# Prompt attention: probabilities turned by VectorE in 32 x 32 blocks, value products in tiles of 32 rows and 64 columns

### Which function is being tuned?

```python
def block(i):                                  # 128 queries, all keys up to them
    p_cmp = where(cvalid, softmax(q . ck * SCALE), 0)      # 31 compressed blocks
    o_cmp = einsum('bghqn,bngd->bqghd', p_cmp, cv)
    p_slc = softmax(where(smask, q_rot . k_sel * SCALE, NEG_INF))   # all 8 blocks are among the top 16
    o_slc = einsum('bghqk,bgqkd->bqghd', p_slc, v_sel)
    p_win = softmax(where(wmask, q_rot . wk * SCALE, NEG_INF))      # window 512 = the prompt
    o_win = einsum('bghqw,bwgd->bqghd', p_win, wv)
    return gates[..., 0:1] * o_cmp + gates[..., 1:2] * o_slc + gates[..., 2:3] * o_win
```

### What was edited?

The probabilities are turned by VectorE in blocks of 32 x 32 from PB to PT, without TensorE and PSUM. A block turned in this way stays on its own 32 partitions, so partition block n holds keys 32 j to 32 j + 31 for queries 32 n to 32 n + 31. The values must be on the same partitions for every j, so they are kept four times, rotated by 32 partitions each; the three copies are made by six DMAs from SBUF to SBUF. A product then takes 32 rows (n), 64 columns (e) and 128 moving elements (four heads of 32 queries); blocks above the diagonal are left out. Each n has a bank of M, in which two query tiles add up. The products of both jp are done together after the second, so their order is br, jp. The sums are drained at the end of a group of eight steps. PB, PT and the values take other places, so the load of four window keys and of out1's second slot, the low split of out1's first slot, and the samples' keys wait for the last products or sums.

```diff
-        (PB, PT, PTB), e = packed(h_at, ("PB", [P, 2, 4, SEQ], F32), ("PT", [P, 4, 512], F32), ("PTB", [P, 4, 512], F32))
-        assert e <= g_at
+        (PBA, PBB), pt_at = packed(h_at, ("PBA", [P, 4, SEQ], F32), ("PBB", [P, 4, 2 * P], F32))
+        assert pt_at + 20480 <= g_at
+        PT = {3: at("PT3", [P, 4, 2, 4 * P], F32, pt_at), 0: at("PT0", [P, 4, 2, P], F32, pt_at + 16384),
+              2: at("PT2", [P, 4, 2, 3 * P], F32, pt_at), 1: at("PT1", [P, 4, 2, 2 * P], F32, pt_at + 12288)}
...
+        VT = [VTK, at("VT1", [P, QT, 2, 256], F32, wc_at),
+              at("VT2", [P, QT, 2, 256], F32, wh_at + 2 * SLOT * 4 + S0["out1"] % 2 * SLOT * 4),
+              at("VT3", [P, QT, 2, 256], F32, wr_at + (S0["out1"] + 1) % 2 * SLOT * 4)]
...
-        STEPS = [(gp, i, jp, br) for gp in range(2) for two in ((3, 0), (2, 1)) for jp in range(2) for br in range(2)
+        STEPS = [(gp, i, jp, br) for gp in range(2) for two in ((3, 0), (2, 1)) for br in range(2) for jp in range(2)
                  for i in two]
...
+        def pair_no(g, n):
+
+            return 5 * g + n + 2
+
+        PV_ALL = pair_no(GROUPS - 1, 3)
+
+        def pv_before(hu):
+
+            g, x = hu // 8, hu % 8
+            if x >= 4:
+                return pair_no(g, x % 2)
+            return pair_no(g - 1, 3 if x else 2) if g else 0
...
+            turn_values(sp)
             load_out1(sp, 0)
-            load_out1(sp, 1)
...
+            sp.wait_ge(pv_done.sem, PV_ALL)
+            for n in range(4, NS):
+                cache(1, n, 0)
+            load_out1(sp, 1)
...
+        def turn_values(sp):
+
+            for b in range(1, 3):
+                q_wait_drained(sp, Q_OF["tok", QT - 1, b])
+            sp.wait_ge(cmp_done.sem, 2)
+            sp.wait_ge(tile_done.sem, U0["inq"] + 6)
+            slot_free(sp, S0["out1"] + 1)
+            for r in range(1, SUBS):
+                c = 32 * r
+                sp.dma_start(VT[r][0:P - c, :, :, :], VTK[c:P, :, :, :]).then_inc(d_vt, 16)
+                sp.dma_start(VT[r][P - c:P, :, :, :], VTK[0:c, :, :, :]).then_inc(d_vt, 16)
...
-            def turn(hu, q, kt):
-
-                gp, i, jp, br = STEPS[hu]
-                bank = q_bank(pe, q)
-                if kt is None:
-                    pe.wait_ge(c_ready.sem, gp + 1)
-                    for j in range(4):
-                        mm = pe.transpose(bank[0:2 * NC, j * P:(j + 1) * P],
-                                          TC[gp][:, i, 2 * j:2 * j + 2, :].rearrange("p e c -> p (e c)"), IDENT)
-                else:
-                    for x, (jj, e) in enumerate(HEADS):
-                        pe.wait_ge(p_ready.sem, 4 * hu + x + 1)
-                        y = 2 * e + jj
-                        mm = pe.transpose(bank[:, y * P:(y + 1) * P], PB[:, hu % 2, x, kt * P:(kt + 1) * P], IDENT)
-                q_fill.on(mm)
-
-            def pv(hu, q, kt):
-                gp, i, jp, br = STEPS[hu]
-                q_wait_drained(pe, q)
-                if kt is None:
-                    pv_done.on(pe.matmul(o_bank(hu), CVK[:, gp, :], pt_slot(q)[0:2 * NC, :],
-                                         start=True, stop=False))
-                else:
+            def cmp_values(g):
+                gp = g // 2
+                pe.wait_ge(c_turned.sem, gp + 1)
+                if g == 0:
+                    for q in (Q_CV, Q_CV + 1):
+                        q_wait_drained(pe, q)
+                two = slice(1, 3) if g % 2 else slice(0, QT, 3)
+                for n in range(SUBS):
                     for e in range(2):
-                        r = slice(e * HD, (e + 1) * HD)
-                        c = gp * P + e * HD
-                        mm = pe.matmul(M[r, 2 + hu % 2, jp * 256:(jp + 1) * 256], VTK[:, kt, br, c:c + HD],
-                                       pt_slot(q)[:, e * 256:(e + 1) * 256], start=False, stop=LAST[hu] and kt == i)
-                    pv_done.on(mm)
-
+                        mm = pe.matmul(M[e * HD:(e + 1) * HD, n, 0:2 * P], CVK[rows32(n), gp, e * HD:(e + 1) * HD],
+                                       TC[gp][rows32(n), two, :, :].rearrange("p i (j e) c -> p e i j c", e=2)[:, e],
+                                       start=True, stop=False)
+                pv_done.on(mm)
+
+            def values(hu):
+                gp, i, _, br = STEPS[hu]
+                pe.wait_ge(p_turned.sem, 2 * hu + 2)
+                for kt in range(i + 1):
+                    for j in range(SUBS):
+                        for n in range(j if kt == i else 0, SUBS):
+                            v = VT[(j - n) % SUBS]
+                            for e in range(2):
+                                c, k = gp * P + e * HD, kt * P + 32 * j
+                                mm = pe.matmul(M[e * HD:(e + 1) * HD, n, (i > 1) * P:(i > 1) * P + P], v[rows32(n), kt, br, c:c + HD],
+                                               PT[i][rows32(n), :, e, k:k + 32], start=False,
+                                               stop=hu % 8 == 7 and kt == i and j == n)
+                pv_done.on(mm)
...
-                now, late = banks(hu) if hu < len(STEPS) else [], banks(hu - 1) if hu else []
-                if hu >= 9 and FIRST[hu - 1]:
-                    pe.wait_ge(o_out.sem, 2 * (hu // 8) - 1 if hu % 8 == 1 else 2 * (hu // 8))
-                def products():
-                    for q, kt in late[-1:] * (hu > 0 and FIRST[hu - 1]) + late[0:len(late) - (hu > 0 and FIRST[hu - 1])]:
-                        pv(hu - 1, q, kt)
-                if hu != 1:
-                    products()
-                for jj in range(2):
-                    for q, kt in part(now, jj):
-                        turn(hu, q, kt)
-                    if hu + 2 < len(STEPS):
+                if hu + 2 < len(STEPS):
+                    for jj in range(2):
                         scores(hu + 2, jj)
-                if hu == 1:
-                    q_wait_drained(pe, Q_CV)
-                    products()
                 if hu == 0:
                     turn_cv()
+                if hu and STEPS[hu - 1][2]:
+                    g = (hu - 1) // 8
+                    if (hu - 1) % 8 == 2:
+                        if g:
+                            pe.wait_ge(o_out.sem, 2 * g)
+                        cmp_values(g)
+                        if g == 0:
+                            pe.wait_ge(d_vt, 16 * 6)
+                    values(hu - 1)
...
+            pe.wait_ge(o_out.sem, len(PAIRS))
...
-            def o_low(hu):
-
-                gp, i, _, _ = STEPS[hu]
-                dve.wait_ge(o_hi.sem, LAST[0:hu + 1].count(True))
-                o_out.on(dve.tensor_tensor(
-                    G[:, gp * 4:gp * 4 + 4, 1, i * P:(i + 1) * P], o_bank(hu).rearrange("p (j q) -> p j q", j=4),
-                    G[:, gp * 4:gp * 4 + 4, 0, i * P:(i + 1) * P].bitcast(F32), ALU.subtract))
+            def o_low(g):
+
+                dve.wait_ge(o_hi.sem, 2 * g + 2)
+                for x in range(2):
+                    gp, i, _, _ = STEPS[8 * g + x]
+                    o_out.on(dve.tensor_tensor(o_part(gp, i, 1), o_sum(i), o_part(gp, i, 0).bitcast(F32), ALU.subtract))
+
+            def turn(hu, jj):
+
+                _, i, jp, _ = STEPS[hu]
+                if jj == 0 and pv_before(hu):
+                    dve.wait_ge(pv_done.sem, pv_before(hu))
+                dve.wait_ge(p_ready.sem, 4 * hu + 2 * jj + 2)
+                p_turned.on(dve.transpose(PT[i][:, 2 * jp + jj, :, :], pb(hu)[:, 2 * jj:2 * jj + 2, 0:(i + 1) * P]))
+
+            def cmp_turn(gp):
+                dve.wait_ge(c_ready.sem, gp + 1)
+                tc = TC[gp][:, :, :, :].rearrange("p i x c -> p (i x c)")
+                c_turned.on(dve.transpose(tc, tc))
...
+            def o_high(g):
+                act.wait_ge(pv_done.sem, pair_no(g, 3))
+                for x in range(2):
+                    gp, i, _, _ = STEPS[8 * g + x]
+                    o_hi.on(act.activation(o_part(gp, i, 0), o_sum(i), ACT.Copy))
...
-                    for q, rows in part(turned(hu), jj):
-                        drain_pt(dve, 0, q, rows)
+                    turn(hu, jj)
...
-                if hu >= 2 and jj == 0:
-                    act.wait_ge(q_fill.sem, q_step[hu - 2] + STEPS[hu - 2][1] + 1)
+                if hu >= 2:
+                    act.wait_ge(p_turned.sem, 2 * (hu - 2) + jj + 1)
```

More of the change, by code:

```diff
@@ L290, in program @@
             tmp_at, ("CA", [P, N_CA], F32), ("CBF", [P, 3 * P], BF16), ("GT", [P, QT, 48], F32),
-            ("CVT", [P, NCOL], F32), ("CKT", [P, NCOL], F32), ("CVK", [2 * NC, 2, P], F32))
+            ("CVT", [P, NCOL], F32), ("CKT", [P, NCOL], F32), ("CVK", [P, 2, P], F32))
         assert e <= tmp_end, (e, tmp_end)
@@ L327, in program @@
         SECOND_KV = slots("CC_", [s_at + 4096, s_at + 6144] + tiles(8, 9, 10, 11, 13))
-        KEYS = [BEFORE[0:8], BEFORE[8:16]]
+        KEYS = [BEFORE[4:12], BEFORE[12:16] + BEFORE[0:4]]
+        VT = [VTK, at("VT1", [P, QT, 2, 256], F32, wc_at),
```

(93 more changed lines are left out.)

### What does the profiler show before the change?

One profiled execution on the slowest core, in us unless ns is written; L12 is line 12 of the kernel. 1 busy time (PEld: TensorE's weight loads), 2 busy tenths in 40 slices (PEclk: granted clock), 3 DMA queues, 4 the chain that ended last, 5 costly groups with the idle time before them and its releaser, 6 DMA issues. The chain is left out here.

```text
span 1300.7 us, 27427 instructions
## 1 busy us (share of the span) xinstructions
PE 1249.8 (96%) x10338; PEld 1168.7 (90%) x10338; DVE 843.7 (65%) x1437; ACT 716.3 (55%) x1365; POOL 845.3 (65%) x723
## 2 busy tenths in 40 slices
PE   7999999999999999899999998989999999999997
PEld 6999999999999999899987555657999999998997
DVE  6438587777776766711756677654877777767564
ACT  5421467776775566512313566643677766755565
POOL 6535348888887878844311554541588888878775
PEclk9999999999999999999999999999999999999999
DMA  5332223343333232427864042031233443332331
GB/s 181 104 98 68 97 66 98 109 119 98 98 103 101 90 98 98 131 75 167 190 149 99 18 145 66 2 90 34 65 99 98 113 115 98 99 106 90 98 98 66
DMA packets 188303, 128.11 MB, mean 98 GB/s; under 512 B 31613, under 2 KB 183221, under 8 KB 188175
## 3 DMA queue, kind: packets, MB, share of 16 engines
q1 hardware_dynamic: 188174, 126.40, 34.3%
HBM read 117.82 MB, written 5.38 MB: 95 GB/s over the span
## 5 line engine op out<-in xcount | busy, mean ns | idle before, releaser
L2575 POOL TENSOR_TENSOR WL<-WR,WH 128x512 fp32r<-128x512 f32 x122 | 174.5, 1461 | 199.1 <-ACT WH L614 199.1
L953 PE MATMUL M<-HB,WH 128*128 128x260 f32 x1184 | 232.5, 283 | 3.5 <-DVE TA L1005 2.1
L787 POOL TENSOR_TENSOR WL<-WR,WH 128x512 fp32r<-128x512 f32 x164 | 212.8, 1308 | 22.6 <-ACT WH L779 22.5
L787 POOL TENSOR_TENSOR WL<-WLR,WH 128x512 fp32r<-128x512 f32 x124 | 159.1, 1299 | 71.3 <-ACT WH L779 71.3
L515 PE MATMUL PG<-H,WH 128*128 128x260 f32 x1184 | 193.9, 286 | 1.9 <-DVE P L686 1.5
L953 PEld LDWEIGHTS M<-HB,WH 128*128 128x128 f32 x1184 | 186.5, 188 | 5.8 <-POOL WL L787 3.2
L953 PE MATMUL M<-HB,WL 128*128 128x260 f32 x656 | 184.6, 281 | 0.0
L953 PE MATMUL PG<-G,WH 128*128 128x260 f32 x672 | 177.5, 283 | 0.0
L953 PE MATMUL PG<-FB,WL 128*128 128x260 f32 x592 | 167.4, 283 | 0.0
L953 PE MATMUL PG<-FB,WH 128*128 128x260 f32 x592 | 167.0, 282 | 0.0
L515 PEld LDWEIGHTS PG<-H,WH 128*128 128x128 f32 x1184 | 161.7, 188 | 3.1 <-DVE P L686 1.6
(11 more groups left out here) (340 smaller groups left out, 3033.8 us busy)
## 6 DMA issues: line engine op xcount, KB each, us to landing
WR<-in_w_ffn_in SPq DMA_DIRECT2D x88, 512.0 KB, 5.0
WR<-in_w_in SPq DMA_DIRECT2D x32, 512.0 KB, 4.7
WR<-in_w_ffn_out SPq DMA_DIRECT2D x32, 512.0 KB, 4.5
WR<-in_w_ffn_out SPq DMA_DIRECT2D x16, 384.0 KB, 3.7
WR<-in_w_in SPq DMA_DIRECT2D x18, 256.0 KB, 4.5
WR<-in_w_out SPq DMA_DIRECT2D x8, 512.0 KB, 4.0
PST<-in_cache_kv SPq DMA_DIRECT2D x32, 128.0 KB, 2.2
WR<-in_w_out SPq DMA_DIRECT2D x16, 256.0 KB, 5.6
```

Source lines behind the costliest of these rows:

```text
L787: u_lo.on(pool.tensor_tensor(four(home(WL, sg, op)), src, four(home(WH, sg, op)).bitcast(F32), ALU.subtract))
L953: mm = pe.matmul(bank, w[:, q * P:(q + 1) * P], x_part(sg, p, other, n, q), start=op in ("A11", "S1", "S2") and q == 0 and n == 0 and w is wh,
L2575: low = pool.tensor_tensor(WL[:, b, cols], WR[:, b, cols], WH[:, b, cols].bitcast(F32), ALU.subtract)
```

### How long did it take before?

| | |
|---|---|
| median of 3 runs | 1300.74 us (1298.98 to 1301.93) |
| profiled execution | 1302.45 us, span 1300.7 us |
| granted TensorE clock, mean share of full speed | 0.995 |
| TensorE busy | 1249.8 us (96%) |
| VectorE, ScalarE, GpSimd busy | 843.7, 716.3, 845.3 us |

### What did the forecast say?

The prediction took TensorE to limit the attention, beside a chain of 4 us a step. Some 20 us gained there, all returned by bursts, plus some 5 us for copies and waits, gave 1306 us, range 1278 to 1342.

### Faster or slower?

The edit cost 2.0% of the run time.

The changed kernel takes 1328.87 us (1322.61 to 1330.38, 4 runs) against 1301.34 us before in the same comparison: ratio 1.0204, 95% interval 1.0174 to 1.0235. It is slower by 27.5 us. The profiled execution took 1330.38 us, its span is 1328.6 us.

What follows compares the result with a forecast made beforehand.

Steps and rivals of the forecast that it cites:

- the sum: Whole kernel: some 20 us gained on TensorE, all returned by bursts, some 5 us added, giving 1306 us.
- TensorE limits the attention and would lose about 87 us: Attention, 32 steps of about 4.9 us: TensorE is the limit; transposes (44.9 us) and value products (21.8 and 20.7) go.
- 67 us for 2,240 records: New value and compressed-branch products on TensorE: 1,120 products, two records each, taken at 30 ns a record.
- The rival with eight tiles side by side at about 17 ns a record: Attention: bursts hide behind the chain, steps take 4.2 us, time 1283 us; no chance of its own, faster had 0.40.
- VectorE gets at most 54 us of turning for 27 us of copies: VectorE in attention: 40,960 elements per partition to turn at the copy's pace, bringing it near 4 us a step.
- the work which TensorE gains, some 20 us: TensorE in attention: about 20 us less work after the removed and added products, but with lost overlap.
- the chain beside TensorE: Attention: scores, row maximum, two exponentials, then next scores in the same bank, estimated at 4 us a step.
- bursts return 0.7 to 0.9 us a step: Attention: scores and buffer-reusing turns wait behind value bursts of 7 or 5 us every fourth step, returning the whole gain.
- rotated values and the wait for the last sums add 5 us: Around the attention: 3 MB of copies ahead of the query swaps and waiting before the sample keys add some 5 us.

### Why the time came out above the forecast

The kernel was forecast slightly slower, 1306 us, with slower only a little likelier than faster; it took 1328.87 us, 2.0% more than before. The direction came out as forecast, but the loss is more than five times the 5 us that were forecast; that the time lies inside the range of 1278 to 1342 us is owed to the width of that range and not to the sum. The main cause of the loss is that the value products, now done in bursts, stand in line with the chain of scores, row maxima, exponentials and turns instead of running beside it: with 960 of the 1,088 value products left out the kernel took 1296.28 us, 32.6 us less, and 0.5% less than before. Beneath it lies the cause that left nothing to pay for this: VectorE's turns stand in the same chain, in front of the row maxima. With half of the turning left out as well, the kernel took 1278.53 us, another 17.8 us less.

Point by point:

- That TensorE limits the attention and would lose about 87 us of transposes and products: right. The value products cost 52.8 us of its time after and those of the compressed branch 4.6 us; the forecast had put both at 67 us for 2,240 records, 30 ns each, and they took 26 ns each on average, at a mean clock of 0.71 (720 to 850 us). The rival with eight tiles side by side at about 17 ns a record had its pace right for the full clock: there 16 records followed each other in 0.23 us, 14 ns each. Its conclusion, 1283 us, was wrong, since the bursts did not hide behind the chain; they cost 32.6 us.
- That VectorE gets at most 54 us of turning for 27 us of copies: right, 52.8 us.
- That the work which TensorE gains, some 20 us, can shorten the kernel, since the chain beside TensorE takes only 4 us a step where a step took 4.9: this is the step that failed. The chain was added up from scores, row maximum and exponentials, and the turns were counted as VectorE's busy time only. They are serial: a step turns, takes a row maximum, turns, takes a row maximum, and the exponentials wait for the row maxima (ScalarE's wait for row maxima was 7.2 us before the change, 71.5 us after it, and 61.3 us with the value products nearly gone). Copies stood at the same place of VectorE's order before, but only half as many microseconds of them. With the bursts nearly gone the whole stage, from the first scores to the samples' keys, took 170.1 us against 176.8 before: 6.7 us gained, 0.2 us a step, and not 20.
- That bursts return 0.7 to 0.9 us a step: the mechanism was right, the size a little low. The stage took 201.6 us with the bursts and 170.1 us without: 31.5 us, 1.0 us a step. VectorE's turns waited 27.3 us for value products, 2.0 us once these were left out. Over 32 steps the forecast's own figure is 22 to 29 us, more than the 20 us of gain that it was said to return; the sum took the two as equal. Against the sum's own terms, 13 us of gain did not come and the bursts took 11.5 us more than the 20 entered for them; together that is a little more than the 23 us by which the forecast fell short.
- That rotated values and the wait for the last sums add 5 us: it came to about 3 us. The copies landed 6 to 10 us after their issue, the last of which was at 695 us, and the first value product came at 732 us, so no product waited for them; the swapped queries waited 1.7 us for their DMAs, as before. The keys of the samples waited 3.0 us for the sums.
- The clock was not in the forecast at all. TensorE's granted clock was 1.00 throughout the attention before and 0.71 from 720 to 850 us after; it was at 0.50, the 1.2 GHz level, in stretches where TensorE had stood waiting (725 to 730 us: busy for 1.34 of 5 us), and back at 1.00, the 2.4 GHz level, towards the end of a long burst. The Trainium skill says the same in "TensorE: Matmul & The Clock Gate", Part 1, What's actually happening: "the default state is throttled, and activity releases the throttle"; this trace agrees, with 0.50 in the gaps. It is a smaller part of the loss: with idle products only ahead of the long bursts, the bursts' busy time fell from 52.8 to 45.1 us and the time by 6.3 us, to 1322.55; at the full clock throughout, the bursts would be busy for some 40 us, an estimate from bursts that ran at it, so the clock is behind at most 13 us of them. For the scores it cost nothing that could be measured once the bursts were gone: with few value products, idle products raised the clock from 0.64 to 0.86 and shortened the scores by 20 us, and the time went from 1296.28 to 1295.33 us. Filling gaps throughout the stage did not pay either: 1327.7 us with three idle products in about half of the steps, 1335.33 with six.

The costs need not add up in the full kernel: what half the turning is worth was measured only with the bursts gone, and what the low clock costs the scores while the bursts are there was not measured. Whether a second buffer for the turned probabilities would hide the bursts was not tried (the place that holds the probabilities has 512 bytes per partition left), nor whether taking the row maxima ahead of the turns would shorten the chain.

### What carries over to other kernels?

When work is taken off the engine that limits a stage, price the chain that remains in order, not each engine's busy time: on an engine with a fixed order, what stands in front of an instruction that somebody waits for costs time although that engine is not full (16 to 18 of 25.3 us of turning here). Work gathered into bursts, even if it is cheaper in total, is paid for where the others have to wait for it: here 32.6 us of time for 43.1 us of bursts, though TensorE had lost more work than it got. And an engine that has been relieved may run slower on what is left, since its gaps lower its clock (from 1.00 to 0.71 here); look whether that lies on the path before paying to prevent it.

### What did the hardware show that was not expected?

- Eight f32 products in tiles of 32 rows and 64 columns run side by side: 16 records of 128 elements took 0.23 us at the full clock (808.02 to 808.25 us) and 0.44 us at the low one (801.52 to 801.96 us). The Trainium skill describes such overlap in "TensorE: Matmul & The Clock Gate", Part 3: Packing small matmuls; the trace agrees, with 14 ns a record against 67 ns for the products of 32 columns, four side by side and over 256 elements, of the kernel before.
- VectorE's turn of f32 in 32 x 32 blocks took 1,227 ns for 1,024 elements per partition and 424 ns for 256: hardly different from a row maximum over as many (1,191 and 409 ns).
- A burst of 232 records that began at the low clock took 5.5 us, most of it at the low level (0.65 from 825 to 830 us, 1.00 from 830 us on). A burst as long that ran at 1.00 from its start took 3.87 us (three idle products in about half of the steps). A burst pays for the idle time ahead of it.
